# The final row norms moved into the last two sample blocks of a mixture-of-experts layer

### Which function is being tuned?

```
h = rmsnorm(x, norm_mix);  u = h @ w_in                    # 1024 + 256 tokens, D = 1024
y = concat(rmsnorm(conv(u_b, u_c, u_x)), rmsnorm(fourier(u_f)))
x = x + y @ w_out
h = rmsnorm(x, norm_ffn);  aff = softmax(h @ w_router)     # 16 experts
gates, idx = top_k(aff.T, cap)                             # 128 prompt, 32 sample tokens each
ye = (silu(h[idx] @ w_gate) * (h[idx] @ w_up)) @ w_down    # F = 2816
x = x.at[idx].add(ye * gates)                              # prompt and sample separately
y = rmsnorm(x, norm_final)
```

### Which lines change?

Row buffers go from five to six. The norms of tiles 0 to 2 move into the sample block after unit 21, those of tiles 3 to 5 into the one after unit 28, and those of tiles 6 to 9 follow units 29 and 30. In the blocks three squares are made before the three roots. The loads of tiles 3 to 5 wait until the fifth down unit is done; the stores of tiles 0 to 2 and the two gathers come behind them. The squares of tiles 0 to 2 write to fj, which shares the place of accP.

```diff
-FX = 5
-NORMS = {INS + 2: (0,), INS + 3: (1,), INS + 4: (2,), INS + 5: (3,), INS + 6: (4,), INS + 8: (5,), INS + 9: (6, 7),
-         INS + 10: (8, 9)}
+FX = 6
+ROWS_STOP = {2: (0, 1, 2), 3: (3, 4, 5)}
+ROWS_UNIT = {INS + 7: (6, 7), INS + 8: (8, 9)}
...
             def load_rows(t):
+                if t >= FX:
+                    pool.wait_ge(f_out[t - FX], 16)
                 pool.dma_start(fx[t % FX][:, :], acc_t[t]).then_inc(f_in[t % FX], 16)
...
+            pool.wait_ge(xg_ps, E)
+            for t in range(3):
+                load_rows(t)
+            pool.wait_ge(p_ok, E * NC)
+            pool.wait_ge(pe_unit, (E - 1) * UNITS + INS + 5)
+            for t in range(3, FX):
+                load_rows(t)
+            for t in range(3):
+                store_rows(t)
             pool.wait_ge(cg_ok, E * 4)
+            pool.wait_ge(fs_ok, 3)
             pool.indirect_dma_start(accP[:, :], None, acc,
...
             pool.indirect_dma_start(accS[:, :], None, acc_q,
...
-            pool.wait_ge(xg_ps, E)
-            for t in range(3):
+            for t in range(FX, FX + 3):
                 load_rows(t)
-            pool.wait_ge(pe_s, (E - 1) * SAMPLE + NC)
-            for t in range(3, FX):
-                load_rows(t)
-            for t in range(2):
-                store_rows(t)
-            for t in range(2, TILES):
-                if t + 3 < TILES:
-                    pool.wait_ge(f_out[(t + 3) % FX], 16)
-                    load_rows(t + 3)
+            store_rows(3)
+            load_rows(FX + 3)
+            for t in range(4, TILES):
                 store_rows(t)
...
-            def row_norm(t):
-                if t == 0:
+            def row_squares(t):
+                act.wait_ge(f_in[t % FX], 16 * (t // FX + 1))
+                if t:
+                    act.wait_ge(fs_ok, t)
+                if t == 3:
                     act.wait_ge(p_ok, E * NC)
...
+                act.activation(fj[:, :] if t < 3 else bank(4, 2), fx[t % FX][:, :], ACT.Square,
+                               accum_out=fss[:, t:t + 1]).then_inc(fs_ok, 1)
+
+            def row_root(t):
                 act.wait_ge(fs_ok, t + 1)
...
                         if 0 < b <= NB:
                             product_s(e, b - 1)
+                        if last:
+                            for t in ROWS_STOP.get(b, ()):
+                                row_squares(t)
+                            for t in ROWS_STOP.get(b, ()):
+                                row_root(t)
                         if b < NB:
                             silu_s(e, b)
```

More of the change, by code:

```diff
@@ L61 @@
 HALF = SEQ // 2
-FX = 5
-NORMS = {INS + 2: (0,), INS + 3: (1,), INS + 4: (2,), INS + 5: (3,), INS + 6: (4,), INS + 8: (5,), INS + 9: (6, 7),
-         INS + 10: (8, 9)}
+FX = 6
+ROWS_STOP = {2: (0, 1, 2), 3: (3, 4, 5)}
+ROWS_UNIT = {INS + 7: (6, 7), INS + 8: (8, 9)}
 GROUPS = ((0, 4), (4, 8), (8, TILES))
+HOME = tuple(t % FX for t in range(TILES))
 EARLY = 3
@@ L185, in build @@
         pvs = at("pvs", 75 * KB, [P, 2, P])
-        fx = [at(f"fx{n}", o * KB, [P, D]) for n, o in enumerate((86, 90, 94, 76, 80))]
+        fx = [at(f"fx{n}", o * KB, [P, D]) for n, o in enumerate((86, 90, 94, 76, 80, 108))]
         gfinq = at("gfinq", 98 * KB, [P, DQ])
@@ L190, in build @@
         accS = at("accS", 103 * KB, [P, DQ])
+        fj = at("fj", 99 * KB, [P, D])
         gfin = at("gfin", 104 * KB, [P, D])
@@ L234, in build @@
         ident_ok = sem("ident_ok")
-        x_in = [sem(f"x_in{t}") for t in range(TILES)]
         x_sq = sem("x_sq")
@@ L395, in _ @@
             for t in range(2):
-                sp.dma_start(xt[:, t, :], x_t[t]).then_inc(x_in[t], 16)
+                sp.dma_start(xt[:, t, :], x_t[t]).then_inc(raw_in[t], 16)
             sp.dma_start(gmix[:, :], norm_mix[0].rearrange("(k p) -> p k", p=P), allow_slow_non_contiguous=True).then_inc(gmix_in, 16)
@@ L486, in _ @@
             for s in range(FX):
-                sp.wait_ge(f_out[s], 16 * len(range(s, TILES, FX)))
+                sp.wait_ge(f_out[s], 16 * HOME.count(s))
             sp.wait_ge(z_out, 32)
@@ L589, in _ @@
                                     bass.IndirectOffsetOnAxis(sidx[:, 1:2], 0)).then_inc(acc_in, 16)
-            pool.wait_ge(xg_ps, E)
-            for t in range(3):
+            for t in range(FX, FX + 3):
                 load_rows(t)
-            pool.wait_ge(pe_s, (E - 1) * SAMPLE + NC)
-            for t in range(3, FX):
-                load_rows(t)
-            for t in range(2):
-                store_rows(t)
-            for t in range(2, TILES):
-                if t + 3 < TILES:
-                    pool.wait_ge(f_out[(t + 3) % FX], 16)
-                    load_rows(t + 3)
+            store_rows(3)
+            load_rows(FX + 3)
+            for t in range(4, TILES):
                 store_rows(t)
             for s in range(FX):
-                pool.wait_ge(f_out[s], 16 * len(range(s, TILES, FX)))
+                pool.wait_ge(f_out[s], 16 * HOME.count(s))
             pool.wait_ge(z_ok, 1)
@@ L617, in square_x @@
                 s = t % 2
-                act.wait_ge(x_in[t], 16)
+                act.wait_ge(raw_in[t], 16)
                 if t >= 2:
@@ L785, in split_hi @@
             def split_hi(e, i):
-                act.wait_ge(raw_in[slot_of(i)], e * 80 + (32, 64, 80)[i // RAW])
+                act.wait_ge(raw_in[slot_of(i)], e * 80 + ((32, 64, 80)[i // RAW] + 16 * (slot_of(i) < TILES)))
                 if isinstance(e, int) and e == 0 and i < SPL:
@@ L823, in product_s @@
                                ACT.Copy).then_inc(gs_ok, 1)
-            def row_norm(t):
-                if t == 0:
+            def row_squares(t):
[3 more added lines that the diff above has]
+                if t == 3:
                     act.wait_ge(p_ok, E * NC)
-                act.wait_ge(f_in[t % FX], 16 * (t // FX + 1))
-                act.activation(bank(4, 2), fx[t % FX][:, :], ACT.Square, accum_out=fss[:, t:t + 1]).then_inc(fs_ok, 1)
+                act.activation(fj[:, :] if t < 3 else bank(4, 2), fx[t % FX][:, :], ACT.Square,
+                               accum_out=fss[:, t:t + 1]).then_inc(fs_ok, 1)
+            def row_root(t):
                 act.wait_ge(fs_ok, t + 1)
@@ L858, in expert @@
                     if last:
-                        for t in NORMS.get(i, ()):
-                            row_norm(t)
+                        for t in ROWS_UNIT.get(i, ()):
+                            row_squares(t)
+                            row_root(t)
                     if i == UNITS - 1 and not last:
@@ L1267, in expert @@
                                 product_lo(e, c)
+                        if last:
+                            for t in ROWS_STOP.get(b, ()):
+                                row_scale(t)
                         if b < NB:
```

### What did one profiled run look like?

One profiled execution on the slowest core, in us unless ns is written; L12 is line 12 of the kernel. 1 busy time (PEld: TensorE's weight loads), 2 busy tenths in 40 slices (PEclk: granted clock), 3 DMA queues, 4 the chain that ended last, 5 costly groups with the idle time before them and its releaser, 6 DMA issues.

```text
span 2506.9 us, 45173 instructions
## 1 busy us (share of the span) xinstructions
PE 2433.0 (97%) x18367; PEld 1914.9 (76%) x18367; DVE 1635.8 (65%) x1368; ACT 1344.2 (54%) x1243; POOL 225.8 (9%) x207
## 2 busy tenths in 40 slices
PE   7999999499999999999999999999999999999996
PEld 6988888377777777777777777777777777777775
DVE  5443549676767676767676767676767575767665
ACT  6322332265656565656565656565656565656555
POOL 0020000101010101010101010202020101010201
PEclk9999999699999999999999999999999999999998
DMA  6002242457878787878787787878787878787877
GB/s 202 26 26 70 87 156 93 172 215 269 312 268 314 265 317 264 313 269 307 275 300 281 295 287 288 294 282 299 276 305 271 311 265 316 261 320 261 320 288 284
DMA packets 295968, 628.14 MB, mean 251 GB/s; under 512 B 21360, under 2 KB 72688, under 8 KB 295536
## 3 DMA queue, kind: packets, MB, share of 16 engines
q1 hardware_dynamic: 284160, 587.87, 63.7%
q0 software_dynamic: 11632, 37.51, 5.0%
HBM read 599.10 MB, written 26.21 MB: 249 GB/s over the span
## 4 chain that ended last, share of the span: by engine, by line
PE 92%; DVE 4%; DMA 2%; issue 1%; ACT 1%; POOL 0%; SPq 0%; POOLq 0%; DVEq 0%; ACTq 0%
PE ps L378 21%; PE ps L379 20%; PE ps L380 20%; PE ps L1544 12%; PE ps L1323 9%; PE ps L1552 6%; PE ps L1562 2%; DVE i L1073 1%; DVE v L1071 1%; DVE A L1075 1%; PE ps L1503 1%; DMA raw<-in_w_gate_dram 1%; DMA raw<-in_w_down_dram 1%; PE ps L1571 0%; PE ps L1466 0%
## 5 line engine op out<-in xcount | busy, mean ns | idle before, releaser
L1206 DVE TENSOR_TENSOR spl_l<-raw,spl_h 128x2048 fp32r<-128x2048 f32 x528 | 1209.1, 2292 | 547.6 <-ACT spl_h L791 547.5
L791 ACT ACTIVATE spl_h<-raw 128x2048 fp32r<-128x2048 f32 x528 | 1011.8, 1917 | 589.6 <-PE ps L380 395.9
L378 PE MATMUL ps<-spl_h,xT 128*128 128x512 f32 x1408 | 554.2, 394 | 0.7 <-DVE spl_l L1206 0.7
L379 PE MATMUL ps<-spl_l,xT 128*128 128x512 f32 x1408 | 549.0, 390 | 0.0
L380 PE MATMUL ps<-spl_h,xT 128*128 128x512 f32 x1408 | 548.2, 389 | 0.0
L378 PEld LDWEIGHTS ps<-spl_h,xT 128*128 128x128 f32 x1408 | 264.2, 188 | 75.7 <-issue 18.9
L1544 PE MATMUL ps<-raw,xTs 128*32 128x256 f32 (+1 forms) x6144 | 314.2, 362 | 0.0
L380 PEld LDWEIGHTS ps<-spl_h,xT 128*128 128x128 f32 x1408 | 264.3, 188 | 56.0
L379 PEld LDWEIGHTS ps<-spl_l,xT 128*128 128x128 f32 x1408 | 264.4, 188 | 53.1
L378 PE MATMUL ps<-spl_h,g 128*128 128x512 f32 x704 | 278.3, 395 | 2.7 <-DVE spl_l L1206 2.7
L379 PE MATMUL ps<-spl_l,g 128*128 128x512 f32 x704 | 274.5, 390 | 0.0
(11 more groups left out here) (231 smaller groups left out, 1982.4 us busy)
## 6 DMA issues: line engine op xcount, KB each, us to landing
raw<-in_w_up_dram SPq DMA_DIRECT2D x352, 512.0 KB, 8.6
raw<-in_w_gate_dram SPq DMA_DIRECT2D x352, 512.0 KB, 10.1
raw<-in_w_down_dram SPq DMA_DIRECT2D x176, 1024.0 KB, 13.6
win_raw<-in_w_in_dram SPq DMA_DIRECT2D x16, 512.0 KB, 3.9
xt<-in_x_dram SPq DMA_DIRECT2D x10, 512.0 KB, 8.8
xr<-in_x_dram SPq DMA_DIRECT2D x10, 512.0 KB, 3.9
acc_dram<-xr SPq DMA_DIRECT2D x10, 512.0 KB, 2.7
xn_dram<-xn SPq DMA_DIRECT2D x10, 512.0 KB, 2.9
```

The lines of the kernel that those rows point to most:

```text
L378: eng.matmul(o, a_h, b_h, start=first, stop=False, skip_group_check=True)
L379: eng.matmul(o, a_h, b_l, start=False, stop=False, skip_group_check=True)
L791: act.activation(spl_h[:, i % SPL, :], raw[:, slot_of(i), :], ACT.Copy).then_inc(sh_ok, 1)
L1206: dve.tensor_tensor(spl_l[:, i % SPL, :], raw[:, slot_of(i), :], spl_h[:, i % SPL, :].bitcast(F32), ALU.subtract).then_inc(sl_ok, 1)
```

### How fast was the old version?

| what | value |
|---|---|
| median of three runs | 2511.07 us (2508.27 to 2511.11) |
| profiled execution | 2508.75 us |
| its span | 2506.9 us |
| TensorE busy | 2433.0 us (97%) |
| VectorE busy | 1635.8 us (65%) |
| ScalarE busy | 1344.2 us (54%) |
| DMA, mean over the span | 251 GB/s |
| mean granted TensorE clock | 0.987 |

### Faster or slower?

Run time stayed within half a per cent, down by 0.17%.

The changed kernel takes 2504.57 us, the median of ten runs, where the kernel before takes 2509.47 us in ten runs beside it: 4.9 us between the medians. The ratio of the two is put at 0.9983, 0.17% faster, with a 95% interval of 0.9975 to 0.9991, clear of no change. The span of the profiled execution went from 2506.9 to 2501.5 us, 5.4 us.

A forecast was written before the change was run, and what follows sets the result against it. TensorE was taken to bound the last expert, the end hanging on row tile 9. Tile 9 coming 6 us earlier, less 1 to 2 us contention, gave a 4.7 us gain: 2506.4 us, range 2502.5 to 2510.8.

The forecast's parts named there:

- Where TensorE's time came from: Last expert: moving two loads and the first norms saves TensorE 3 us in the down units, moving the gathers about 1 us early.
- What the change adds: Last expert: two more table loads, 2.6 us, one in ScalarE's 4.5 us idle time; three VectorE row scales ahead of a split per block.
- What held tile 9's load before: End of the kernel before: tile 9's load waits for a store, about 5.3 us until the next load (2473.51 to 2478.77).
- The sum for tile 9: End: tile 3 scaled near 2473, store 5.3 us, load 6, norm and scale 3; tile 9 near 2487, 6 us earlier.
- Contention: Around the last weights of the last expert: takes 1 to 2 us back from tile 9's 6 us.
- The way to no gain: Last two weight units: new loads share DMA engines, norms and split delayed, time near 2511 us; chance within 0.2% 0.50.
- The total: Whole kernel: a gain of 4.7 us to 2506.4 us; chance of over 0.2% faster 0.46.

### Why was the prediction right about the time, and where its steps missed?

**The cause.** The end of this kernel hangs on one DMA, the load of the last row tile (128 tokens whose sums are loaded, normalised and stored), tile 9: its norm and the last sums follow one after the other. In the kernel before, in the changed kernel and in seven of the eight others that have tile 9, ScalarE's square of tile 9 waited for that load. The change issues it 4.3 us earlier (139.64 us behind a fixed mark in the expert before, against 143.90), and the end is 5.4 us earlier (161.34 against 166.72). Two things pull that load forward. One is that TensorE no longer waits in the last expert; the other is the order of GpSimd's DMAs, in which the load of tile 9 no longer stands behind the store of tile 5. Undoing them separately gave:

| end, us behind the mark | tile 5's norm late, tile 9's load behind tile 5's store | tile 5's norm in the sample block after unit 28, tile 9's load ahead |
|---|---|---|
| two gathers, two loads and three norms put back, and TensorE's waits with them | 166.57 | 164.42 |
| TensorE without them | 162.75 | 161.34 |

The two partly stand in for each other, as both bring the same load forward, and either alone gives most of the gain. With the old order of tiles 5 to 9 and TensorE's gain kept, the end was 4.0 us ahead of the kernel before (162.75 against 166.72). With that one load alone moved ahead of tile 5's store in the kernel before, TensorE kept all its waits, and the end came 4.0 us earlier too (162.71). Which of the two is the larger is not shown. The edits of the table's first row also move row work itself, and in its run with 164.42 tile 9's square did not wait for its load: ScalarE stood for 3.79 us in the norm of tile 8, for a reason that the profile doesn't name, so that this end is too late by an unknown part.

That TensorE's lateness does not move the end by itself is shown by a third run. With the loads of two row tiles alone put back into the weight stream TensorE ended the prompt's work 3.4 us later, tile 9's load stayed in place, and the end moved by 0.9 us. The load stayed in place since the store of tile 3, which it follows, went 3.5 us later but took 3.6 us less until the load could follow; the two cancelled.

**Where TensorE's time came from: right.** The prediction took 3 us off TensorE in the down units and 1 us early in the last expert. Measured were 3.4 us (from the sample block after unit 21, a stretch of TensorE's work for the sample alone, to the one after unit 28 it was 128.11 − 97.74 = 30.37 us and is 123.30 − 96.29 = 27.01) and 1.45 us (97.74 against 96.29 at the block after unit 21). Putting the two gathers alone back cost TensorE 1.7 us. Putting two row loads back into the weight stream cost 1.65 us by the block after unit 28. Putting the norms of tiles 0 to 2 back, one each behind a split (ScalarE's and VectorE's preparation of a 1 MB weight unit for TensorE), cost 0.99, and both together 3.34: the weights land late, and the first norm and the table load of 1.28 us stand right behind the split that they held up, with no slack left.

Row loads on GpSimd's queue hold up weights on SyncE's queue. With the two row loads put back, 1 MB issued at 2445.06, the split of unit 27 waited 2.90 us for its weights, and in the changed kernel, without them, the splits there waited for TensorE alone. The Trainium skill, "DMA: Bandwidth & Descriptors", section "Queues, rings and completion order", says that each DMA engine takes turns between the queues that have work for it. The trace agrees in that one queue's transfers delay the other's, by those 2.90 us; it does not show the turns.

**What the change adds: right.** Two more table loads were forecast, one of them in ScalarE's idle time in a sample block. In the sample block after unit 21 stand two table loads and three squares, and the next split still waited 0.34 us for TensorE. The Trainium skill, "ScalarE: Activation LUTs", section "What ACT_TABLE_LOAD costs", states about 1283 ns for the load itself, and about 1380 ns of draining beside it. The trace agrees with the first, 1.28 us. It shows nothing of the second here: the roots began at 2443.95, 1.30 us after the start of the load at 2442.65, which itself began right behind the last square.

**What held tile 9's load before: wrong.** The prediction said that it waited for a store, and priced the wait as the time of a store's transfer. Its buffer was free; it stood behind tile 5's store in GpSimd's order, and that store waited 4.25 us for tile 5's scaling, behind the split of the last unit. The step that failed is reading a load behind a store as a wait for a buffer, where the row of the load itself shows no wait. Moved ahead of that store, with nothing else changed, it was issued 2.27 us earlier. In the changed kernel it does wait for a store's landing, 6.19 us.

**The sum for tile 9: right in total, by two errors that cancel.** The prediction added up tile 3's scaling, its store, and tile 9's load, norm and scaling. Tile 3 was to be scaled near 2473 and was, at 2472.8. From its store to tile 9's load the prediction took 5.3 us, measured 6.7 (2473.07 to 2479.80). For the load it took 6 us, measured 4.4 (to the square at 2484.20). Norm and scale were taken as 3 us, measured 2.9. So the last sums could begin at 2487.1, with 2487 forecast; the store was 1.4 us too short and the load 1.6 us too long, which is luck.

**Contention: mis-sized, and in another place.** The prediction gave back 1 to 2 us to contention around the last weights. The splits of units 28 to 31 all waited for TensorE (0.80 us each), none for weights. Given back were 0.5 us, at the end: from the start of the last sums to the end it was 13.9 us (2506.9 − 2492.97) and is 14.4 (2501.5 − 2487.10), as the scatter of the prompt's rows, which waits for tile 9's store to land, begins 6.4 us behind that start and no longer 5.9. The way to no gain, late weights in the last two units, did not come about.

**The total.** A gain of 4.7 us was forecast, from 2511.07 to 2506.4 us, and 4.9 us measured, from 2509.47 to 2504.57, with a ratio just inside 0.2%.

### What carries over to other kernels?

Find the one transfer on which the end hangs and ask what stands ahead of it in its issuing engine's order: an issuer with waits in line can hold a ready load behind a store that waits for something else, and moving one such DMA gained 4.0 us here where a rearrangement of the whole epilogue gained 5.4 (in the traces from the mark; 3.4 and 4.9 us between the medians). Side work belongs into stretches where its engine idles anyway, and its transfers out of the stretch in which the main engine's next data arrive: late data and side work on the engine that splits them cost more together (3.3 us) than apart (1.0 and 1.65 us). Where executions scatter by more than the effect, compare the traces from a mark ahead of the change.

### What did the runs show of the hardware?

Leaving tile 9 out made the last two DMA issues 3.3 and 2.5 us earlier and the end 0.5 us earlier, in part because GpSimd's closing drain, its wait behind its last instruction, took longer. From the list of one source line's instructions (engine, operation, count: shortest, median and longest in ns, first and last start in us), first the changed kernel:

```profile
L96 POOLq DRAIN  x1: 7204/7204/7204, 2494.1 to 2494.1; - x1
```

The same without tile 9:

```profile
L96 POOLq DRAIN  x1: 8742/8742/8742, 2492.4 to 2492.4; - x1
```

In the kernel before it took 6.72 us, and in the ten kernels that have tile 9 it took 6.7 to 7.6 us. Its length alone misleads, though: from the issue of the scatter of the prompt's rows to the end it was 8.02 to 8.11 us in all these ten, and 10.85 us only without tile 9. So what was saved ahead of that scatter reached the end wherever all the work was done. Why it did not without tile 9, and what the drain waits for, stays open.

In eight of the kernels ScalarE stood for 1.1 to 3.8 us at the norm of tile 8 with nothing in the profile to wait for. In three of them (1.14, 1.31 and 3.79 us) this fell between the square of that tile and its root, so that it was not the load of the tile; its cause stays open.
